# Rotary queries sorted as PSUM is read, eight gates computed before the sigmoids, a last tile in halves and denser norms in the last MLP group of a two-layer hybrid trunk

### What does this kernel compute?

```python
def hybrid_layer(x, mem, ...):
    h = rms_norm(x, g_mix)
    z = h @ w_in                       # q, k, v of A and B, q of M, 3 gates of 1024
    o_a = dilated_mixer(rope(q_a) * scale, rope(k_a), v_a)   # (window, dilation) = (128,1), (512,4), (2048,16)
    o_b = moba_attn(rope(q_b) * scale, rope(k_b), v_b)       # blocks of 256, the best 3 past ones and the own
    o_m = memory_attn(q_m * scale, rms_norm(mem, g_mem), w_mkv)
    gates = sigmoid(z_gates)
    y = gates[0] * (o_a @ w_pa) + gates[1] * (o_b @ w_pb) + gates[2] * (o_m @ w_pm)
    x = x + y @ w_o
    return x + relu(rms_norm(x, g_mlp) @ w_up) ** 2 @ w_down
# after two layers: rms_norm(x, norm_final)
```

### Which lines change?

- **Sorting.** For q of units 4 and 5, ScalarE's copy and VectorE's cosine product read the PSUM bank by residues and write in sorted order, so the permutation, the sine product and the two additions work on sorted data; the additions then write runs.
- **Statistics.** The matmul `stat` of square c is put before square c+3 rather than after square c+2.
- **Gates.** Beside the three gates computed during unit 5, five more are put in front of all sigmoids (eight banks in all), two of them of channel block 1; the sums of A for tiles 0 and 1 come before the first sigmoid, those of 2 and 3 at block 2. Banks of blocks 0 and 1 are taken in the order in which they come free.
- **First unit.** `km` comes before the second rotary addition; the wait for the last `down` becomes one for the last `wo`, as `uT` and `rT` now lie in the space of `oT` rather than of `set0`, and the DMA of `set0`'s constants is issued at the MLP's start.
- **Memory norm.** For layer 1 it is queued at the MLP's weight group 1 of layer 0, not within unit 2.
- **MLP.** In group 7, `down` of tile 2 comes before `up` of tile 3. There each `up` matmul group has 3 background steps instead of 1, and each `down` of tiles 2 and 3 has 2. `down` waits for each quarter of `uT` by itself.
- **End.** The last `down` of tile 3 runs as 2 x 256 columns, and the final norm of the first half is queued before the second half.

```diff
 # norm_gen
         for c in range(8):
+            if c >= 3:
+                stat(c - 3)
             si, free = ring["nq"].take()
             sqs.append(add("sqr", ...))
-            if c >= 2:
-                stat(c - 2)
             yield
+        stat(5)
         stat(6)
         s = stat(7)
 # qk_group
+        d = DIL[u - 3] if u > 3 and which == 0 else 1
+        c = add("sqcp", of=s["id"], bank=b, slot=si, free=free, d=d)
 # unit_fill
-        if u == 2:
+        if u == 2 and l == 0:
             for _ in norm_gen("mem", l, 0, 256, ..., to="P"):
-                yield 0.5
+                yield 1.5
 # first_groups
         rope_add(pk, tp, "tmpC")
         yield from v_group(l, 0, wu, 4 * tt, toks_of(0), tt, vover, to)
-        rope_add(pq, tp, "tmpC")
         add("km", l=l, u=0, tt=tt)
+        rope_add(pq, tp, "tmpC")
 # before the mixing
+        for c, t2, i in ((0, 1, 2), (0, 0, 0), (0, 1, 0), (1, 0, 1), (1, 0, 2)):
+            ...
+            b, bfree = bank["H"].take()
+            for kc in range(0, 8, 2):
+                s = add("gate", l=l, half=0, c=c, t2=t2, i=i, wi=wc, bank=b, bfree=bfree, kc=kc)
+            ahead[(c, t2, i)] = (b, s["id"])
+        sums_of_A((0, 1))
 ...
-                if (half, c) == (0, 1):
+                if (half, c) == (0, 2):
                     sums_of_A((2, 3))
 ...
-                    if (half, c, t2, i) == (0, 0, 1, 2):
-                        sums_of_A((0, 1))
 # MLP
+                if (g, tt) == (7, 2):
+                    order += [("down", 7, 2), ("up", 7, 3)]
 ...
+                    for _ in range(3 if g == 7 else 1):
+                        bg_step()
 ...
+                parts = ((0, 256), (256, 256)) if (l, g, tt) == (DEPTH - 1, 7, 3) else ((0, 512),)
+                for off, n, co in [(o, n, co) for o, n in parts for co in range(8)]:
+                    if (off, co) == (256, 0):
+                        at = dict(xat)
+                        bgq.append((tt, norm_gen("x", l, tt, 256, ..., final=True, off=0)))
 ...
-                    bg_step()
+                    for _ in range(2 if g == 7 and tt > 1 else 1):
+                        bg_step()
 # buffers
-        uT = [flat0[:, i * 2048:(i + 1) * 2048]... for i in range(2)]
-        rT = [flat0[:, 4096 + i * 512:4096 + (i + 1) * 512] for i in range(2)]
+        uT = [oflat[:, 2048 + i * 2048:4096 + i * 2048]... for i in range(2)]
+        rT = [oflat[:, 6144 + i * 512:6656 + i * 512] for i in range(2)]
 # TensorE, down
-                    w.wait_ge("u", s["uid"])
                     for jj in range(4):
+                        w.wait_ge("u", s["uids"][jj])
 # ScalarE, copy (VectorE's cosine product likewise, with the table read by residues too)
-                    e.activation(out=sq[s["slot"]][:], in_=banks[s["bank"]][:, :], func=AF.Identity)...
+                    o, a = sq[s["slot"]][:], banks[s["bank"]][:, :]
+                    if s["d"] > 1:
+                        o, a = runs(o, s["d"]), by_residue(a, s["d"])      # "p (r i) -> p r i", "p (i r) -> p r i"
+                    e.activation(out=o, in_=a, func=AF.Identity)...
 # GpSimd's rotary addition (VectorE's likewise)
-                    if s["u"] > 3 and s["which"] == 0:
-                        dst = residues(sets[...][0:64, 0, :], s["tt"], d)
-                        a, b = a.rearrange("p (i r) -> p i r", r=d), b.rearrange("p (i r) -> p i r", r=d)
+                    if d > 1:
+                        dst, a, b = residue_rows(sets[...][0:64, 0, :], s["tt"], d), runs(a, d), runs(b, d)
```

More of the change, by code:

```diff
@@ L259, in bg_flush, with norm_gen @@
             bg_step()
-    def norm_gen(src, l, tt, n, gidx, ver, at, over=(), final=False, to="G"):
+    def norm_gen(src, l, tt, n, gidx, ver, at, over=(), final=False, to="G", off=0):
         b, bfree = bank[to].take()
@@ L283, in norm_gen @@
             if final:
-                s = add("out", c=c, tt=tt, r=r["id"], tb=tb)
+                s = add("out", c=c, tt=tt, r=r["id"], tb=tb, off=off, n=n)
                 left["tmpB"][tb] = (("outmul", s["id"]),)
@@ L303, in qk_group @@
         si, free = ring["sq"].take()
-        c = add("sqcp", of=s["id"], bank=b, slot=si, free=free)
+        d = DIL[u - 3] if u > 3 and which == 0 else 1
+        c = add("sqcp", of=s["id"], bank=b, slot=si, free=free, d=d)
         ta, fa = ring["tmpA"].take()
-        m = add("cosm", of=c["id"], l=l, tt=tt, bank=b, ta=ta, free=fa)
+        m = add("cosm", of=c["id"], l=l, tt=tt, bank=b, ta=ta, free=fa, d=d)
         bank_left[b] = (("cosm", m["id"]),)
         yield 2
-        return dict(l=l, u=u, tt=tt, which=which, sq=si, cp=c["id"], cos=m["id"], ta=ta, over=over)
+        return dict(l=l, u=u, tt=tt, which=which, sq=si, cp=c["id"], cos=m["id"], ta=ta, over=over, d=d)
     def rope_add(p, to="G", tn="tmpB"):
@@ L394, in unit_fill @@
             yield from mem_kv(l, wmem[l])
+        for t0 in (8, 12):
+            yield from v_group(l, u, wi, t0, toks, 3, vover)
         if u == 1:
@@ L398, in unit_fill, with unit_cost @@
                     yield from qm_group(l, wqm[l], tt, ch)
[L399 to L403, removed]
+    def unit_cost(u, l=1):
+        return 64 + 8 + 32 + (21 if u < 3 else 0) + (16 if u == 2 else 0) + (64 if u == 1 else 0) + (26 if u == 2 and l == 0 else 0)
     def qm_group(l, wi, tt, ch):
@@ L485, in gates_ahead @@
                 if kc == 6:
-                    ahead[(t2, i)] = (b, s["id"])
+                    ahead[(0, t2, i)] = (b, s["id"])
                 yield 2
@@ L563, in attend, with first_unit, first_groups @@
             fill.rest()
+    def first_unit(l, wu, tt, to, tp, qover, vover, beside=2):
+        bg_flush(tt)
+        for step in first_groups(l, wu, tt, to, tp, qover, vover):
+            for _ in range(beside):
+                bg_step()
+            yield step
+    def first_groups(l, wu, tt, to, tp, qover, vover):
+        pk = yield from qk_group(l, 0, wu, tt, 1, qover, to)
+        pq = yield from qk_group(l, 0, wu, tt, 0, qover, to)
+        rope_add(pk, tp, "tmpC")
+        yield from v_group(l, 0, wu, 4 * tt, toks_of(0), tt, vover, to)
+        add("km", l=l, u=0, tt=tt)
+        rope_add(pq, tp, "tmpC")
     add("init")
@@ L572, in plan @@
         hm = (l, "x", 1)
-        wu = w_next(l, T_UNIT)
-        prev_end = last.get("down")
+        if l == 0:
+            wu = w_next(l, T_UNIT)
+            add("aug", l=l, which="set0", over=())
         freed = {tt: (("h", (hv, tt, 7)),) + ((("xst%d" % tt, l),) if l else ()) for tt in range(NT)}
-        add("aug", l=l, which="set0", over=(prev_end,) if prev_end else ())
         add("aug", l=l, which="mq", over=freed[0])
         add("aug", l=l, which="set1", over=freed[1])
[L580 to L587, removed]
-                bg_step()
[L589 to L596, removed]
-            rope_add(pq, tp, "tmpC")
-            add("km", l=l, u=0, tt=tt)
         if l == 0:
@@ L602, in plan @@
                 bgq.append((tt, norm_gen("x", 0, tt, 512, 0, hv, lambda c, tt=tt: ("xpart%d" % (4 * tt + c // 2), 0))))
-        now(first_unit(0))
-        now(first_unit(1))
+        if l > 0:
+            wu = w_next(l, T_UNIT)
+        fq, fv = ((wo_end,), (last["pv"],)) if l else ((), ())
+        now(first_unit(l, wu, 0, "M", "M", fq, fv))
+        now(first_unit(l, wu, 1, "M", "M", fq, fv))
         bg_flush(2)
-        attend(tiles_B(l, 0, 0, (0,)) + tiles_B(l, 0, 1, (0,)), Fill(first_unit(2), 24))
-        attend(tiles_B(l, 0, 0, (1,)), Fill(first_unit(3), 24))
+        attend(tiles_B(l, 0, 0, (0,)) + tiles_B(l, 0, 1, (0,)), Fill(first_unit(l, wu, 2, "P", "S", fq, fv), 24))
+        attend(tiles_B(l, 0, 0, (1,)), Fill(first_unit(l, wu, 3, "P", "S", fq, fv), 24))
         bg_flush()
@@ L687, in plan, with take @@
                     turns_of = ((0, 1), (0, 2), (0, 0), (1, 1), (1, 2), (1, 0))
-                ring_of = "H" if (half, c) == (0, 0) else "M"
+                first = half == 0 and c < 2
+                def take():
+                    if not first:
+                        return bank["M"].take()
+                    b = free_banks.popleft()
+                    return b, bank_left[b]
                 sg = {0: [], 1: []}
                 for t2, i in turns_of:
-                    if (half, c, t2, i) == (0, 0, 1, 2):
-                        sums_of_A((0, 1))
                     rn = "tmpC" if i == 1 else "tmpA"
                     ti, free = ring[rn].take()
-                    if (half, c) == (0, 0) and (t2, i) in ahead:
-                        b, g = ahead[(t2, i)]
+                    if half == 0 and (c, t2, i) in ahead:
+                        b, g = ahead.pop((c, t2, i))
                     else:
-                        b, bfree = bank[ring_of].take()
+                        b, bfree = take()
                         for kc in range(0, 8, 2):
@@ L703, in plan @@
                     bank_left[b] = (("sig", s["id"]),)
+                    free_banks.append(b)
                     bg_step()
```

(45 more changed lines are left out.)

75 lines of the change are left out of this document (47 added, 28 removed).

### What does the profiler show before the change?

How to read it: one execution, slowest core, us unless ns; L and a number is a source line. 1 busy time by engine, 2 the same in 40 slices (tenths; PEclk the granted TensorE clock), 3 DMA queues, 4 the chain that set the end, 5 groups by cost and what they waited for, 6 DMA issues and landing times.

```text
span 2189.4 us, 38225 instructions; the slowest of 8 cores (2172.2 to 2189.4 us)
## 1 busy us (share of the span) xinstructions
PE 2063.8 (94%) x12748; PEld 1041.6 (48%) x12748; DVE 1024.8 (47%) x1632; ACT 872.3 (40%) x1578; POOL 704.5 (32%) x587
## 2 busy tenths in 40 slices
PE   4889988899999999999978999889999999999997
PEld 1456655344444444444445566554444444444443
DVE  4644367334435444444576535653353444444447
ACT  4568855423323111111356787562242311111114
POOL 2312244342423333333323123534244223333331
PEclk9899999999999999999999999999999999999998
DMA  8111112644442222222321100165434222222213
GB/s 218 31 27 20 18 19 75 171 77 71 75 94 39 39 39 39 39 40 39 106 85 30 31 17 17 19 172 109 77 71 80 54 39 39 39 39 39 39 20 154
DMA packets 20188, 133.94 MB, mean 61 GB/s; under 512 B 2440, under 2 KB 2568, under 8 KB 12752
## 3 DMA queue, kind: packets, MB, share of 16 engines
q0 software_dynamic: 12816, 85.99, 22.0%
q1 hardware_dynamic: 7184, 45.50, 6.1%
HBM read 200.68 MB, written 16.78 MB: 99 GB/s over the span
## 4 chain that ended last, share of the span: by engine, by line
PE 82%; DVE 5%; POOL 4%; issue 4%; DMA 2%; ACT 2%; SPq 1%; DVEq 0%; ACTq 0%; POOLq 0%
PE ps L1073 20%; PE ps L1082 19%; PE ps L1044 15%; PE ps L1064 5%; PE ps L909 4%; PE ps L1055 4%; PE ps L981 4%; PE ps L938 3%; POOL xT_sb L1326 2%; PE ps L1022 2%; DMA xT_sb<-xT 2%; POOL set L1326 2%; PE ps L884 1%; DVE tmpB L1190 1%; PE ps L920 1%
## 5 line engine op out<-in xcount | busy, mean ns | idle before, releaser
L1280 DVE TENSOR_TENSOR xT_sb<-ps,xT_sb 128x512 f32<-128x512 f32 x576 | 397.0, 691 | 547.9 <-PE ps L1082 418.9
L1343 POOL TENSOR_TENSOR set<-set 128x512 bf16<-128x512 bf16 x256 | 270.8, 1058 | 599.5 <-ACT set L1159 599.5
L1082 PE MATMUL ps<-set,wr 128*128 128x512 bf16 x2048 | 458.0, 379 | 1.3 <-DVE xT_sb L1280 1.3
L1073 PE MATMUL ps<-hT,wr 128*128 128x512 bf16 x2048 | 454.1, 379 | 1.3 <-DVE hT L1172 1.3
L1159 ACT ACTIVATE set<-ps 128x512 bf16<-128x512 f32 x256 | 152.8, 597 | 679.5 <-PE ps L1073 674.4
L1140 ACT ACTIVATE xT_sb<-ps 128x512 bf16<-128x512 f32 (+1 forms) x624 | 326.0, 547 | 187.2 <-PE ps L973 48.5
L1044 PE MATMUL ps<-hT,wr 128*128 128x512 bf16 x1536 | 367.2, 381 | 6.2 <-DVE tmpA L1275 3.5
L1082 PEld LDWEIGHTS ps<-set,wr 128*128 128x128 bf16 x2048 | 200.0, 98 | 244.3 <-issue 5.9
L1073 PEld LDWEIGHTS ps<-hT,wr 128*128 128x128 bf16 x2048 | 200.3, 98 | 243.4 <-issue 2.2
L1044 PEld LDWEIGHTS ps<-hT,wr 128*128 128x128 bf16 x1536 | 150.6, 98 | 187.5 <-issue 10.7
L909 PE MATMUL ps<-hT,wr 128*128 128x512 bf16 x768 | 222.4, 394 | 7.7 <-DMA wr<-wstream 5.9
(11 more groups left out here) (109 smaller groups left out, 2047.6 us busy)
## 6 DMA issues: line engine op xcount, KB each, us to landing
wr<-wstream POOLq DMA_DIRECT2D x42, 1024.0 KB, 8.0
wr<-wstream POOLq DMA_DIRECT2D x32, 960.0 KB, 8.3
wr<-wstream POOLq DMA_DIRECT2D x11, 768.0 KB, 7.6
xT_sb<-xT SPq DMA_DIRECT2D x16, 512.0 KB, 20.3
xT_sb<-xT SPq DMA_DIRECT2D x4, 2048.0 KB, 11.6
xspill<-xT_sb SPq DMA_DIRECT2D x4, 2048.0 KB, 7.6
xT_sb<-xspill SPq DMA_DIRECT2D x4, 2048.0 KB, 13.1
outT<-xT_sb SPq DMA_DIRECT2D x16, 512.0 KB, 2.7
```

The source lines that it names most:

```text
L1073: m = e.matmul(banks[s["bank"]][:, :], lhsT=wU[:, kc, s["j"] * 128:(s["j"] + 1) * 128], rhs=hT[:, kc, s["tt"] * 512:(s["tt"] + 1) * 512], ...
L1082: m = e.matmul(banks[s["bank"]][:, :], lhsT=wD[:, jj, s["co"] * 128:(s["co"] + 1) * 128], rhs=uT[s["ui"]][:, jj, :], start=jj == 0, stop=j ...
L1280: e.tensor_tensor(out=dst, in0=banks[s["bank"]][:, :], in1=dst, op=ALU.add).then_inc(sem["x"], C.up("x", i))
L1343: e.tensor_tensor(out=uT[s["ui"]][:, s["j"], :], in0=r, in1=r, op=ALU.mult).then_inc(sem["u"], C.up("u", i))
```

### What were the times without the change?

| | |
|---|---|
| time, median of 3 (lowest to highest) | 2184.89 us (2182.57 to 2186.66) |
| the profiled execution's own time | 2190.95 us |
| its span on the slowest core; over all cores | 2189.4 us; 2172.2 to 2189.4 us |
| TensorE (PE) busy | 2063.8 us, 94% of the span |
| VectorE (DVE), ScalarE (ACT), GpSimd (POOL) busy | 1024.8, 872.3, 704.5 us |
| chain that ended last | TensorE 82%, VectorE 5%, GpSimd 4%, issue 4%, DMA 2%, ScalarE 2% |
| GpSimd's rotary addition (L1326) into `xT_sb` | 48, mean 2172 ns |
| GpSimd's rotary addition (L1326) into `set` | 32, mean 2389 ns; shortest 1484, longest 4313 |
| VectorE's rotary addition (L1198), between 250 and 500 us | 12 of mean 1291 ns, 8 of mean 1573 ns |
| weight groups of the MLP, layer 0 and layer 1 | about 660 to 1097 us, and to 2169 us |

### What was expected?

TensorE was taken to set the time, with gains only in its gaps. Terms of 9 + 5 + 5 + 4 = 23 us, less 3 for disturbance by new orders, gave 2165 us, between 2153 and 2178.

### Faster or slower?

Change in run time: -1.3%.

The changed kernel took 2154.86, 2156.90 and 2158.99 us, 0.9872 times the kernel before (95% interval 0.9853 to 0.9892), or 28 us less. (Three more executions, of 2215.49 to 2480.52 us, in which the cores of one die ran longer at a lower granted clock, are left out of the ratio; two of them are among the four whose median is 2249.43 us.) The profiled execution took 2158.99 us, and its slowest core spans 2157.4 us.

What follows compares the result with a forecast made beforehand.

Steps and rivals of the forecast that it cites:

- Rotary sorting: In the rotary step, GpSimd's strided additions come down towards its plain ones and free the buffers: 3 us faster.
- Layer boundary: Norms of tiles 0 to 2 leave the queue there: 9 us, plus 3 us from a shorter stalled stretch and higher clock.
- New order: Last weight group: down of the last tile directly follows its up, ScalarE crowded by squares; stall of 3 us per layer.
- End: Behind the MLP's last matmul, 256 columns halve the steps, tile 2's norm is gone: 8 us less, 3 back by stall.
- Mixing: In the mixing, five more gates computed ahead cover the 3.5 us bank wait and small ones: 5 us over both layers.
- Memory norm: The memory norm moved under the MLP: worth 1 us.
- Strides on PSUM: Sorted query tiles: strided PSUM reads 2 us longer each hold the rotary chain, cost some 30 us, ending at 2195; slower: 0.04.
- unnamed disturbance: Whole kernel: 3 us taken off the summed gain for what new orders usually disturb.

### Why the total held and most of its terms did not

The forecast was 2165 us (2153 to 2178), and the kernel took about 2157. The main cause of the gain is the sorting of the queries: with it alone the kernel before took 0.9882 times its time (26 us less), and the changed kernel without it took 1.0000 times (0.9989 to 1.0011). Term by term:

**Rotary sorting, forecast 3 us, measured 24 to 28.** This is the step that failed most: a strided write was priced by one named wait. The strided additions had been seen at up to 4.3 us on GpSimd, but their cost was read from the permutation's bank waits, 16.1 us over the whole span, of which a part was taken. That list puts each pause down to what ended it last. The chain was longer: an addition of 2.43 us on VectorE and one of 4.24 us on GpSimd hold the buffers of the cosine product, and VectorE's emptying of other banks comes late behind its own (TensorE waited 1.16 us for such a copy when only GpSimd's addition was made plain). It had to be read from the stage: units 3 and 4 of a layer held 11.8 us of pauses in 96.0 at a granted clock of 0.95, and afterwards 4.3 in 84.0 at 1.00, with the same 760 matmuls (84.22 us busy, then 79.73). So 7.5 us of each layer's 12 are pauses, and 4.5 us are the same matmuls at the full 2.4 GHz, which the forecast had not counted here at all. In the median core TensorE's clock was at the 1.2 GHz level for 97.5 us of the whole span in the kernel before, 55.7 in the changed one, 67.8 with the sorting alone and 76.5 with all but the sorting.

**Layer boundary, forecast 9 us faster after a 3 us stall, measured 4.9 us slower.** The claim was that norms pushed into the last weight group leave the queue behind it. They did: the stretch up to the first exponential of layer 1 went from 26.42 to 20.42 us, though that is half of the 9 + 3 us put on it for the norms and the clock. But VectorE was not free in the group. It adds each bank of `down` into x (0.68 us, while TensorE fills one in 0.86), and one or two multiplies of 0.73 us between two additions make it the slower of the two (1.26 or 1.93 us for each bank). That work was put at nothing. The group went from 45.71 to 56.64 us. With one background step of the norms for each `up` and `down`, instead of two or three, it took 49.41 us and the stretch behind it 24.76, 2.9 us less in sum. The room of 45.70 - 30.47 = 15.2 us that VectorE had in the group holds 20 multiplies of 0.73 us only if they stand where it is idle, during `up`, not between the additions.

**New order, forecast a stall of 3 us in each layer, measured 3.7 and 4.0.** The size was nearly right, though half of the reason was missed. Not only does `down` of tile 3 wait for its `u` (1.21 us): two tiles' `down` also follow each other without an `up` between, and VectorE, at 1.26 us for each bank, cannot catch up. With one background step for each `up` and `down` and the former order the kernel took 0.9842 times the time of before, with one step and the new order 0.9885, so the order costs about 8 us in all.

**End, forecast 5 us faster, measured 6.5 us slower.** What follows the last addition did halve, from 18.50 to 8.28 us, a little more than the 8 us forecast. The part ahead of it grew by 16.7 us (45.64 to 62.38): the final norm's multiplies of tiles 0 to 2 stand between the additions as at the layer boundary, and the halves bring more of them there, since 16 `down` steps in place of 8 each pull a background step. With one background step and the former order, and only the halves kept, the end still took 69.40 us where it took 64.14 before, and TensorE waited 4.2 us for VectorE between half banks. The forecast measured a tail from the last matmul on and did not ask what the work moved ahead of it would displace.

**Mixing, forecast 5 us, measured 9.1 in both layers.** The mechanism, gates computed ahead that cover TensorE's pauses, was right and the size was off: the stretch shortened by 4.6 and 4.5 us, with TensorE's pauses falling from 111.30 - 104.52 = 6.8 to 3.6 us and the clock rising from 0.97 to 1.00 in layer 0. Over both layers the pauses shrank by 5.6 us in the median core, close to the forecast; the rest is the clock, which was not counted. The gain is there in full with all but the sorting (106.83 and 106.48 us, where 111.40 and 110.98 stood before) and all but absent with the sorting alone (111.85 and 110.05), but no run took the gates out by themselves.

**Memory norm, forecast 1 us, measured 5.** Unit 1 of layer 1 went from 63.30 to 57.26 us, and the MLP it moved into grew by 0.87. There too the clock is part of it (0.95 to 1.00); it was read from the stages. With all but the sorting the unit took 57.3 us as well, so it is not the sorting's; no run took the memory norm out by itself, and the change also paced the work filled into that unit anew.

**Strides on PSUM, the way to a slower kernel.** The fear was that each strided read of a PSUM bank by ScalarE and VectorE takes 2 us longer. It did not come. The copy on ScalarE took 0.60 us with a stride of 64 bytes as without, and VectorE's cosine product 0.69 us at 16 bytes and 1.07 at 64. The latter are the queries of unit 5, and unit 4's phase, in which they are made, gained 4.0 us where unit 3's gained 8.1; that the longer products are the reason was not tried. With VectorE's addition alone made plain, where all products read in token order in 0.69 us, unit 4's phase took 43.4 us, no more than the 43.7 with the sorting.

So sorting was undervalued by 21 us and mixing and memory norm by 8, against 14 us too much at the boundary and 11.5 at the end, and 3 us taken off for unnamed disturbance that did not come. The total came out within 8 us through terms that cancel, and that is luck: of its terms only the stall of the new order and the shorter tail were near their size.

### What carries over to other kernels?

Price a slow instruction by the stage in which it stands, pauses and granted clock together, and not by the one wait in the list that names it. Before moving work of an engine off a visible queue into a stage where TensorE is full, compare what that engine then needs for each bank with what TensorE needs to fill one; its average load over the stage says little. And where several parts are changed at once, undo the largest alone: here the six other parts together were worth nothing that can be measured, as some 14 us gained in the mixing and by the memory norm stood against some 11 lost in the last groups and behind them, and with the denser norms and the new order of the last group taken back the kernel took 0.9842 times the time of before instead of 0.9872.

### What did the runs show of the hardware?

A 64 x 512 addition of f32 pairs into bf16 took 0.69 us on VectorE when it wrote runs, and 2.43 to 2.55 us when neighbouring elements lay 1024 bytes (dilation 4) or 256 bytes (16) apart in SBUF. The Trainium skill, SBUF — State Buffer, section "Door 1: The DMA port swizzle", says of SBUF's 16-byte lines that "each access that crosses to a new line pays a penalty"; the trace agrees that such writes cost more, here by a factor of 3.6, and as much at 256 bytes as at 1024.

A strided write of VectorE also slowed GpSimd's addition beside it, from 1.78 to 3.07 us, though GpSimd's own output was plain; GpSimd's stride did not slow VectorE (2.43 us with it, 2.49 without). The Trainium skill, GPSIMD Engine Reference, section "Key points", names contention of the two on their shared SBUF interfaces when a VectorE instruction has two SBUF inputs; these additions have two, and the runs agree that there is contention, but show its size to hang on the stride of VectorE's output.

Reading PSUM by residues cost little where writing SBUF by residues did not. The changed kernel at unit 5, all engines in order of time, a cosine product of VectorE, ScalarE's copy and a sine product, of which the cosine product and the copy read PSUM by residues and both products read the bf16 table so:

```profile
331.63 1.07 DVE L1255 TENSOR_TENSOR tmpA<-ps,rope_sb 128x512 f32<-128x512 f32 x1 [0.61 <-POOL xT_sb L1399]
...
333.36 0.59 ACT L1185 ACTIVATE sq<-ps 128x512 bf16<-128x512 f32 x1
333.60 1.05 DVE L1265 TENSOR_TENSOR tmpB<-ps,rope_sb 128x512 f32<-128x512 f32 x1
```

At dilation 4, with steps of 16 bytes in PSUM and 8 in the table, both products took the plain 0.69 us. At dilation 16 the sine product reads PSUM in runs and takes as long as the cosine product (1.05 to 1.17 us against 1.07), so the 0.4 us over the plain 0.69 come from the table in SBUF, with its step of 32 bytes, or from both; no run separated them.
